# Attention scores over 256 key columns, and a rearranged start, in a streaming encoder layer

## The diff under test

A pair's scores are one matmul per chunk over 256 columns, the 128 high and the 128 low keys side by side, written to two PSUM banks: its own and the first of the two that the values use. ScalarE copies the low half to SBUF, VectorE adds the high half to it there, and masking, maximum and exponentials work on the sum in SBUF. Four dummy matmuls stand before the first query step; the later query pieces are split in halves; the spread of the norm is issued inside the job after the early ones; the split of queries 2 and 3 and of one weight piece moves by a job; two of the four value steps come one or two jobs earlier.

```diff
-WARM = 8
+WARM, WARM_AGAIN = 8, 4
+NORM_AFTER = 2
-SCORE_BANK, TURN_BANK, VALUE_BANK = 4, 5, 6
+TURN_BANK, SCORE_BANK, VALUE_BANK = 4, 5, 6
-SPLIT_BESIDE = {**DRAINED_BESIDE, NORM_JOB: [], NORM_JOB + 1: [3, 1], 5: [], 7: [7, 5]}
+SPLIT_BESIDE = {**DRAINED_BESIDE, NORM_JOB: [], NORM_JOB + 1: [3, 1], 5: [], 8: [5]}
-VALUE_STEPS = [tuple(PAIR_STEPS[s][-1] + n for n in (2, 4, 5)) for s in (1, 3)] + [
+VALUE_STEPS = [tuple(PAIR_STEPS[s][-1] + n for n in steps) for s, steps in ((1, (1, 2, 4)), (3, (0, 1, 3)))] + [
+VALUES_BEFORE_SCORES = [sum(values[0] < step[0] for values in VALUE_STEPS) for step in PAIR_STEPS]
+SCORES_BEFORE_VALUES = [sum(step[0] <= values[0] for step in PAIR_STEPS) for values in VALUE_STEPS]
-LO_FIRST = {0: (0, 1), 1: (1, 4)}
+LO_FIRST = {0: (0, 2), 1: (2, 4)}
...
-    scores_bank = bank[:, SCORE_BANK, :].rearrange("p (c n) -> p c n", n=P)
+    scores_banks = bank[:, SCORE_BANK:VALUE_BANK + 1, :].rearrange("p b (c r n) -> p b c r n", r=2, n=P)
+    pair_probs = probs[:, :, :, :].rearrange("p s (b c) n -> p s b c n", b=2)
...
                     for j in jobs:
                         mm = channel_tile(j, k, tokens)
...
+                    if k == NORM_AFTER:
+                        norm_spread()
...
             def q_step(k):
-                if k == 0:
-                    pe.wait_ge(half_lo_ready, 1)
-                elif k == 1 or k % 2 == 0:
+                if k % 2 == 0:
+                    pe.wait_ge(half_lo_ready, k // 2 + 1)
+                else:
                     pe.wait_ge(wlo_ready, k // 2 + 1)
...
+            def warm(count):
+                for _ in range(count):
+                    nc.tensor.matmul(bank[:, TURN_BANK, 0:P], ident[:, :], ident[:, :], start=True, stop=True)
             def early_jobs():
                 kv_first()
+                warm(WARM_AGAIN)
                 q_step(0)
...
             def scores(s):
...
                 if s:
-                    pe.wait_ge(exp_done, s)
+                    pe.wait_ge(scores_added, s)
...
+                if VALUES_BEFORE_SCORES[s]:
+                    pe.wait_ge(attended, VALUES_BEFORE_SCORES[s])
                 for c in range(NC):
-                    for part in range(2):
-                        mm = nc.tensor.matmul(scores_bank[:, c, :], queries[:, s % 4, c, :],
-                                              keys[:, s % GROUPS, part, c * CHUNK:(c + 2) * CHUNK],
-                                              start=part == 0, stop=part == 1)
+                    mm = nc.tensor.matmul(scores_banks[:, c // 2, c % 2, :, :], queries[:, s % 4, c, :],
+                                          keys[:, s % GROUPS, :, c * CHUNK:(c + 2) * CHUNK], start=True, stop=True)
                 mm.then_inc(scores_done, 1)
...
             def values(i):
...
+                pe.wait_ge(scores_added, SCORES_BEFORE_VALUES[i])
...
                 if j == 0:
                     early_jobs()
-                    norm_spread()
...
+            def copy_low(s):
+                act.wait_ge(scores_done, s + 1)
+                if s >= 2:
+                    act.wait_ge(pT_done, s - 1)
+                A.activation(pair_probs[:, s % 2, :, :, :], scores_banks[:, :, :, 1, :], ACT.Copy).then_inc(low_copied, 1)
             def exponentials(s):
                 act.wait_ge(negm_ready, s + 1)
-                if s >= 2:
-                    act.wait_ge(pT_done, s - 1)
                 for c in range(NC):
-                    A.activation(probs[:, s % 2, c, :], scores_bank[:, c, :], ACT.Exp, bias=negm[:, c:c + 1],
+                    A.activation(probs[:, s % 2, c, :], probs[:, s % 2, c, :], ACT.Exp, bias=negm[:, c:c + 1],
                                  scale=q_scale[:, c:c + 1], accum_out=esum[:, c:c + 1])
...
                 elif k % 2 == 1:
                     split_kv_hi(k // 2 + 1)
-                    split_hi(k // 2)
+                    split_half_hi(k // 2, 0)
+                    split_half_hi(k // 2, 1)
...
+                if j in MAX_AT:
+                    copy_low(MAX_AT[j])
...
             def maxima(s, step):
                 if step == 0:
-                    dve.wait_ge(scores_done, s + 1)
-                    V.tensor_scalar(scores_bank[:, 0, 0:CHUNK], scores_bank[:, 0, 0:CHUNK], halo_mask, None,
+                    dve.wait_ge(low_copied, s + 1)
+                    V.tensor_tensor(pair_probs[:, s % 2, :, :, :], scores_banks[:, :, :, 0, :], pair_probs[:, s % 2, :, :, :],
+                                    ALU.add).then_inc(scores_added, 1)
+                elif step == 1:
+                    dve.wait_ge(scores_added, s + 1)
+                    V.tensor_scalar(probs[:, s % 2, 0, 0:CHUNK], probs[:, s % 2, 0, 0:CHUNK], halo_mask, None,
                                     ALU.add).then_inc(masked, 1)
-                elif step == 1:
                     dve.wait_ge(masked, s + 1)
-                    V.tensor_reduce(mx[:, :], scores_bank, AX.X, ALU.max).then_inc(max_ready, 1)
+                    V.tensor_reduce(mx[:, :], probs[:, s % 2, :, :], AX.X, ALU.max).then_inc(max_ready, 1)
```

More of the change, by code:

```diff
@@ L259, in build_program @@
     uahi_ready, ualo_ready = sem("uahi_ready"), sem("ualo_ready")
-    scores_done, masked, max_ready, top_ready, negm_ready, exp_done = map(
-        sem, ("scores_done", "masked", "max_ready", "top_ready", "negm_ready", "exp_done"))
+    scores_done, low_copied, scores_added, masked, max_ready, top_ready, negm_ready, exp_done = map(
+        sem, ("scores_done", "low_copied", "scores_added", "masked", "max_ready", "top_ready", "negm_ready", "exp_done"))
     den_ready, rden_ready, probs_ready, pT_done, pthi_ready, ptlo_ready = map(
@@ L272, in out_bank @@
         if (t, begin, end) == OUT_PARTS[-1]:
-            return bank[:, SCORE_BANK, 0:end - begin]
+            return bank[:, TURN_BANK, 0:end - begin]
         c = begin // WIDE
@@ L525, in merged_turned @@
                     at = c * WIDE + k * P
-                    mm = nc.tensor.transpose(bank[:, SCORE_BANK + n % 2, k * P:(k + 1) * P],
+                    mm = nc.tensor.transpose(bank[:, TURN_BANK + n % 2, k * P:(k + 1) * P],
                                              merged[:, t, at:at + P], ident[:, :])
@@ L554, in _ @@
             pe.wait_ge(ident_ready, 1)
-            for _ in range(WARM):
-                nc.tensor.matmul(bank[:, TURN_BANK, 0:P], ident[:, :], ident[:, :], start=True, stop=True)
+            warm(WARM)
             for j, (kind, tile, first, n) in enumerate(JOBS):
@@ L628, in _, with split_half_hi @@
             A = nc.scalar
-            def split_half_hi(h):
-                act.wait_ge(half_loaded[h], 16)
-                A.activation(w_hi[:, 0, halves[h]], w_raw[:, 0, halves[h]], ACT.Copy).then_inc((half_hi_ready, whi_ready)[h], 1)
+            def split_half_hi(p, h):
+                if p == 0:
+                    act.wait_ge(half_loaded[h], 16)
+                elif h == 0:
+                    act.wait_ge(raw_loaded[p], 16)
+                A.activation(w_hi[:, p, halves[h]], w_raw[:, p, halves[h]], ACT.Copy).then_inc((half_hi_ready, whi_ready)[h], 1)
             def split_kv_hi(n):
@@ L687, in merged_hi @@
                 A.activation(m_hi[:, c * 4:c * 4 + 4, t * P:(t + 1) * P],
-                             bank[:, SCORE_BANK + n % 2, :].rearrange("p (k n) -> p k n", n=P), ACT.Copy,
+                             bank[:, TURN_BANK + n % 2, :].rearrange("p (k n) -> p k n", n=P), ACT.Copy,
                              scale=0.5).then_inc(mhi_ready, 1)
@@ L752, in _ @@
                     split_kv_hi(k)
-                    split_half_hi(k)
+                    split_half_hi(0, k)
                 elif k % 2 == 1:
                     split_kv_hi(k // 2 + 1)
-                    split_hi(k // 2)
+                    split_half_hi(k // 2, 0)
+                    split_half_hi(k // 2, 1)
                 if k % 2 == 1:
@@ L816, in _, with split_half_lo @@
             V = nc.vector
-            def split_half_lo(h):
-                dve.wait_ge((half_hi_ready, whi_ready)[h], 1)
-                V.tensor_tensor(w_lo[:, 0, halves[h]], w_raw[:, 0, halves[h]], f(w_hi[:, 0, halves[h]]),
+            def split_half_lo(p, h):
+                dve.wait_ge((half_hi_ready, whi_ready)[h], p + 1)
+                V.tensor_tensor(w_lo[:, p, halves[h]], w_raw[:, p, halves[h]], f(w_hi[:, p, halves[h]]),
                                 ALU.subtract).then_inc((half_lo_ready, wlo_ready)[h], 1)
@@ L914, in merged_lo @@
                 V.scalar_tensor_tensor(m_lo[:, c * 4:c * 4 + 4, t * P:(t + 1) * P],
-                                       bank[:, SCORE_BANK + n % 2, :].rearrange("p (k n) -> p k n", n=P), 0.5,
+                                       bank[:, TURN_BANK + n % 2, :].rearrange("p (k n) -> p k n", n=P), 0.5,
                                        f(m_hi[:, c * 4:c * 4 + 4, t * P:(t + 1) * P]), ALU.mult,
@@ L1024, in _ @@
                     split_kv_lo(k)
-                    split_half_lo(k)
```

(4 more changed lines are left out.)

## The program it belongs to

```python
h = rms_norm(x, norm_pre)
proj = h @ w_in      # 1024 -> xa, b, c, z_a, q, k, v, z_b, g_a, g_b
u_a = b_gate * causal_depthwise_conv(c_gate * xa, conv_w) * silu(z_a)
y_a = u_a @ w_proj_a
# attention: 16 query heads, 2 key heads, head size 64, chunks of 64 tokens;
# a query chunk sees its own 64 keys and the 64 before them, and one sink per head
scores = q . k * scale                    # masked where no earlier chunk exists
m = max(max(scores), sink)
p = exp(scores - m)
probs = p / (sum(p) + exp(sink - m))
u_b = (probs @ v) * silu(z_b)
y_b = u_b @ w_proj_b
merged = sigmoid(g_a) * y_a + sigmoid(g_b) * y_b
x = x + rms_norm(merged @ w_out, norm_post)
```

## Where the time went without the edit

| | before |
|---|---|
| time, median of 3 runs | 296.93 us (296.85 to 297.9) |
| the profiled execution's own time | 296.12 us |
| its span, slowest core | 294.6 us |
| TensorE matmul busy | 282.4 us (96%) |
| VectorE busy | 190.6 us (65%) |
| ScalarE busy | 159.6 us (54%) |
| HBM read and written | 174 GB/s over the span |
| granted TensorE clock, 8 to 12 us / 12 to 16 us / 16 to 20 us | 0.79 / 0.78 / 1.00 |

### Its profile

One profiled execution on the slowest core, in us unless ns is written; L12 is line 12 of the kernel. 1 busy time (PEld: TensorE's weight loads), 2 busy tenths in 40 slices (PEclk: granted clock), 3 DMA queues, 4 the chain that ended last, 5 costly groups with the idle time before them and its releaser, 6 DMA issues.

```text
span 294.6 us, 5526 instructions; the slowest of 8 cores (293.9 to 294.6 us)
## 1 busy us (share of the span) xinstructions
PE 282.4 (96%) x1906; PEld 262.7 (89%) x1906; DVE 190.6 (65%) x270; ACT 159.6 (54%) x288; POOL 3.1 (1%) x12
## 2 busy tenths in 40 slices
PE   7699998999999999999999999999989999999992
PEld 6699998999999999999999988888878888888891
DVE  1575888767965656897674777567192768269242
ACT  3776675466383335838535587856844416326020
POOL 1000100000000000000000000000000000000000
PEclk9799999999999999999999999999999999999999
DMA  5998555779938541764744176476256559624021
GB/s 124 303 321 290 175 175 150 210 224 230 320 100 259 168 143 45 239 214 110 252 150 139 49 238 196 162 214 220 70 150 206 154 167 276 188 73 142 1 73 72
DMA packets 15435, 51.50 MB, mean 175 GB/s; under 512 B 1840, under 2 KB 2352, under 8 KB 15408
## 3 DMA queue, kind: packets, MB, share of 16 engines
q1 hardware_dynamic: 15264, 51.12, 56.4%
q10 hardware_dynamic: 144, 0.02, 0.0%
HBM read 50.09 MB, written 1.05 MB: 174 GB/s over the span
## 4 chain that ended last, share of the span: by engine, by line
PE 89%; DVE 3%; DMA 2%; ACT 2%; issue 1%; DVEq 0%; SPq 0%; POOLq 0%; ACTq 0%
PE bank L370 85%; PE bank L490 2%; DMA w_raw<-pieces 2%; DVE w_lo L839 2%; PE bank L503 1%; ACT w_hi L649 1%; PE bank L526 1%; PE bank L536 0%; ACT probs L666 0%; PE bank L544 0%; DVE x_rows L1113 0%; DVE w_lo L821 0%; DVEq L325 0%; ACT w_hi L633 0%; ACT ub_hi L680 0%
## 5 line engine op out<-in xcount | busy, mean ns | idle before, releaser
L649 ACT ACTIVATE w_hi<-w_raw 128x1024 fp32r<-128x1024 f32 x87 | 88.2, 1052 | 71.7 <-PE bank L370 64.6
L370 PE MATMUL bank<-h_hi,w_hi 128*128 128x256 f32 (+1 forms) x384 | 109.9, 286 | 3.6 <-DVE w_lo L821 2.7
L839 DVE TENSOR_TENSOR w_lo<-w_raw,w_hi 128x1024 fp32r<-128x1024 f32 x87 | 103.7, 1219 | 13.4 <-ACT w_hi L649 12.9
L370 PE MATMUL bank<-h_hi,w_lo 128*128 128x256 f32 (+1 forms) x384 | 108.9, 284 | 0.0
L370 PE MATMUL bank<-h_lo,w_hi 128*128 128x256 f32 (+1 forms) x384 | 108.8, 283 | 0.0
L370 PEld LDWEIGHTS bank<-h_hi,w_hi 128*128 128x128 f32 x384 | 73.5, 192 | 4.2 <-issue 4.2
L370 PEld LDWEIGHTS bank<-h_lo,w_hi 128*128 128x128 f32 x384 | 73.6, 192 | 0.0
L370 PEld LDWEIGHTS bank<-h_hi,w_lo 128*128 128x128 f32 x384 | 73.6, 192 | 0.0
L370 PE MATMUL bank<-w_hi,ua_hi 128*128 128x512 f32 (+1 forms) x72 | 26.7, 371 | 0.0
L370 PE MATMUL bank<-w_hi,ua_lo 128*128 128x512 f32 (+1 forms) x72 | 26.4, 366 | 0.0
L370 PE MATMUL bank<-w_lo,ua_hi 128*128 128x512 f32 (+1 forms) x72 | 26.3, 366 | 0.0
(11 more groups left out here) (124 smaller groups left out, 318.7 us busy)
## 6 DMA issues: line engine op xcount, KB each, us to landing
w_raw<-pieces SPq DMA_DIRECT2D x87, 512.0 KB, 4.6
x_rows<-x_own SPq DMA_DIRECT2D x2, 512.0 KB, 7.1
out<-x_rows SPq DMA_DIRECT2D x4, 256.0 KB, 2.6
stage<-x_turned SPq DMA_DIRECT2D x3, 320.0 KB, 8.3
gate_b<-kv_pieces SPq DMA_DIRECT2D x3, 256.0 KB, 8.8
w_raw<-pieces SPq DMA_DIRECT2D x2, 256.0 KB, 6.5
gpost<-norm_post SPq DMA_DIRECT2D x1, 512.0 KB, 8.9
stage<-x_turned SPq DMA_DIRECT2D x2, 160.0 KB, 4.5
```

The costliest lines, as they stand in the source:

```text
L370: mm = nc.tensor.matmul(dst, s, v, start=first and n == 0, stop=last and n == 2, skip_group_check=shared)
L649: A.activation(w_hi[:, p % RING, :], w_raw[:, p % RAW, :], ACT.Copy).then_inc(whi_ready, 1)
L839: V.tensor_tensor(w_lo[:, p % RING, :], w_raw[:, p % RAW, :], f(w_hi[:, p % RING, :]), ALU.subtract).then_inc(wlo_ready, 1)
```

## On the chip

New time over old: 1.0363, so slower.

| | before | after |
|---|---|---|
| time, medians of the first comparison | 297.06 us | 308.08 us |
| ratio to before, 95% interval | | 1.0363 (1.0337 to 1.0389) |
| the profiled execution's own time | 296.12 us | 308.02 us |
| its span, slowest core | 294.6 us | 306.4 us |
| time, medians of the second comparison | 296.74 us | 294.37 us |

The account below looks back on a forecast made before the run. TensorE was taken to bound the kernel through matmul time, rate and few pauses. The sum 296.9 - 2.9 - 1.56 - 0.3 + 0.4 gave 292.5 us; the prediction was 292.6 us, range 291.0 to 295.2.

Parts of the forecast that it names:

- the first pause: TensorE's 2.72 us wait before the first query matmul: four dummies likely keep the clock up, bringing 1.56 us back.
- The scores: Score matmuls on the path: one of 256 columns replaces two of 128, 0.48 instead of 0.84 us per pair, removing 2.9 us.
- the wait that was to lose 0.3 us: TensorE's 0.8 us of waiting for w_lo: moving a query split later may remove it, counted as 0.3 us.
- The 0.4 us charged: Each pair's added ScalarE copy and VectorE addition of 128x512: both engines have idle time, so 0.4 us is added.
- The rival that ended near 302 us: Copy, hand-over and addition delay weight splits 1.2 us per pair, all reaching TensorE, adding 9.6 us; chance of slower 0.06.

Follow-up runs that it names:

- first comparison: The changed kernel with the whole change, against the kernel before: 308.08 us beside 297.06, ratio 1.0363.
- second comparison: The unedited changed kernel run once more, later, beside fresh runs of the kernel before on one chip: 294.37 us beside 296.74, ratio 0.9917.

## Looking back

### Why the prediction was wrong

**The main cause of the measured 308.08 us is a granted clock of 0.81, between TensorE's two levels, on six of the eight cores of the profiled execution, from about 14 to about 173 us.** The four other executions, at 307.87 to 309.59 us, had four or six cores at the same mean clock over the span, 0.90. In the profiled one those cores ended at 305.5 to 306.4 us and the two undisturbed ones, with the same program, at 292.3 and 293.1. In that stretch a matmul of 258 columns started every 0.135 us on a disturbed core and every 0.120 us on an undisturbed one, and core 0 completed 1161 matmuls in 156 us where core 7 completed 1253. The prediction of 292.6 us (291.0 to 295.2) assumed that the clock, once up after the first pause, stays at 1.00 as in the profile before; that is the step that failed. No term of its sum stands for this: nearly all matmuls of that stretch were merely slower.

**Undisturbed, the time falls into the stated range, but not by the sum that led there.** With no core at 0.81, the changed kernel, run again, took 294.37 us against 296.74 before, 2.4 us less where the sum took off 4.4. The scores were sized nearly right; the 1.56 us for the first pause did not reach the end, and the wait that was to lose 0.3 us grew by 1.0 us. That the time lies in the range is in part luck.

**What brings that clock about is open; the change alone does not suffice.** The changed kernel, run again without an edit, showed no 0.81 in four executions. In the later runs, kernels with the four dummies in the pause or ahead of it showed it in none of 25 executions; kernels without them, the kernel before included, in 6 of 52: four of 38 of the kernel before (319 to 331 us), one of ten of the changed kernel without its four dummies (327.36 us) and one of four of the kernel before with the scores alone (325.47 us). Dummies put alone into the kernel before: 296.22 us and a clock of 1.00 on every core. So it also comes without the dummies and without the change, and neither the dummies, nor the full clock in the first query steps, nor the scores bring it about by themselves in most executions. What held it in all five executions of the first comparison is open: the kernel before took 296.85 to 297.9 us in its four executions there, too fast for it, and the changed kernel did not show it when it was run again. The later runs were on two chips, and which chip the first comparison ran on is not on record. That the change makes it likelier under the conditions of that first comparison was not ruled out. Its course was also another one there (160 us, pairs of cores) than in four of the six later cases (all cores of one die, a mean of 0.81 to 0.84 over the whole span); in the other two it came by pairs as well.

The Trainium skill, "TensorE: Matmul & The Clock Gate", Part 1 ("Seeing it yourself"), tells of a peak-current limiter that holds a whole die at 13/16 of the clock, 0.81, once three of its cores run dense matmuls, for as long as they do. The level agrees with the 0.81 here. The rest does not: in the first comparison it came by pairs of cores and, in the profile, ended while the matmuls went on, and the kernel before keeps eight cores busy with mean clocks of 0.988 to 0.997 in its profile. By that rule the kernel before would have been slow as well.

**The scores: right, the term a little large.** The prediction took 0.36 us per pair of heads off, 2.9 us in all. Undisturbed, four matmuls of 256 columns take 0.48 us, as counted. In the chain of waits of the changed kernel, run again, core 2:

```profile
74.50 0.48 PE bank L504 x4
...
102.81 0.47 PE bank L504 x4
```

On this core the whole gain can be read from where the scores stand (columns: shortest, median and longest in ns, start of the first and of the last in us). Kernel before, core 2, span 294.3 us:

```profile
L490 PE MATMUL bank<-keys,queries x64: 222/275/306, 47.3 to 188.1; 128*128 128x128 f32 x64
```

Changed kernel, run again, core 2, span 292.0 us:

```profile
L504 PE MATMUL bank<-keys,queries x32: 278/283/363, 47.4 to 186.1; 128*128 128x256 f32 x32
```

They begin within 0.1 us of each other; from there to the end it is 247.0 us before and 244.6 after, 2.4 us less. The scores put alone into the kernel before, with the banks and value steps that go with them, took 294.56 us against 297.16, a ratio of 0.9915, which is 2.5 us; there all eight cores need 244.3 to 244.7 us from the first score to the end, and 246.5 to 247.0 in the kernel before. The 0.4 us charged for the added ScalarE copy (4.7 us busy) and VectorE sum (5.5 us busy) fits the difference to 2.9. The rival that ended near 302 us, with the weight splits 1.2 us late in each pair, did not come about: with the scores alone the slowest core's waits for those splits sum to 1.2 us behind the start, against 0.8 before.

**The first pause: the mechanism right, its place on the path wrong.** The prediction let 1.56 us come back when the clock holds. The clock did hold, and the 18 matmuls took 2.38 us instead of 3.90, almost the 2.34 that were counted. But the time followed only in part: the dummies put alone into the kernel before took 296.22 us, 0.6 us less, and the scores alone were as fast as the whole change. The profile before could have warned. Its cores 4 and 7 never fell to the lower level in this stretch and ended no earlier. Before, core 4 (span 294.4 us; columns: stretch, length, busy time and instructions of each engine, granted clock, DMA share, GB/s):

```profile
8.00:16.00 8.00, 5.95 (x40) 5.10 (x39) 3.55 (x7) 4.91 (x8) 0.00 (x0) 1.00 0.99 295
16.00:30.00 14.00, 13.05 (x104) 13.09 (x105) 9.96 (x15) 10.43 (x15) 0.46 (x1) 1.00 0.91 301
```

Before, core 0 (span 294.1 us):

```profile
8.00:16.00 8.00, 6.61 (x39) 6.64 (x40) 4.84 (x8) 6.25 (x11) 0.00 (x0) 0.79 1.01 322
16.00:30.00 14.00, 14.00 (x113) 13.87 (x111) 9.96 (x15) 10.12 (x14) 0.86 (x1) 1.00 0.90 296
```

DMA is full in both up to 16 us. From 8 to 16 us the core at full clock completes 40 matmuls and the other 39, and it is busy for less of the time: it stands and waits for split inputs instead. Its first score matmul starts at 47.9 us and that of core 7 at 47.2, those of the six other cores at 47.1 to 47.9. The prediction rested on the rows of one core.

**The wait for w_lo: forecast to shrink, it grew.** The prediction counted 0.3 us off TensorE's 0.8 us wait near 46 us for a weight piece's low part, because a query split moves later. Undisturbed the wait became 1.8 us. The last split that this job needs, and the matmul that waits for it, before (core 3):

```profile
45.77 1.22 DVE L839 TENSOR_TENSOR w_lo<-w_raw,w_hi 128x1024 fp32r<-128x1024 f32 x1
...
47.14 0.36 PE L370 MATMUL bank<-h_hi,w_hi 128*128 128x258 f32 x1 [0.79 <-DVE w_lo L839]
```

and in the changed kernel, run again, core 6:

```profile
44.64 1.23 DVE L862 TENSOR_TENSOR w_lo<-w_raw,w_hi 128x1024 fp32r<-128x1024 f32 x1
...
46.01 0.36 PE L375 MATMUL bank<-h_hi,w_hi 128*128 128x258 f32 x1 [1.81 <-DVE w_lo L862]
```

TensorE is there at 44.20 us (46.01 - 1.81) instead of 46.35 (47.14 - 0.79), 2.15 us earlier; the split ends at 45.87 instead of 46.99, 1.1 us earlier. But the earlier arrival is not what lengthened the wait. With the dummies alone in the kernel before, TensorE is there early too (45.07 us on core 0) and waits as briefly as before:

```profile
45.86 0.36 PE L370 MATMUL bank<-h_hi,w_hi 128*128 128x258 f32 x1 [0.79 <-DVE w_lo L841]
```

In the changed kernel without its four dummies it is there late (46.77 us on core 6) and waits as long as in the changed kernel:

```profile
48.59 0.36 PE L375 MATMUL bank<-h_hi,w_hi 128*128 128x258 f32 x1 [1.82 <-DVE w_lo L862]
```

In every profile without the moved splits and norm spread (the kernel before, and it with the dummies alone or the scores alone) the wait is 0.78 to 0.79 us on all eight cores. In every undisturbed profile with them (the changed kernel, without its four dummies, with all dummies ahead, or with whole query pieces) it is 1.80 to 1.82 us on all eight. So it grew with the moved splits or the moved norm spread. No run separates these two, but the trace speaks for the splits: before (core 3), ScalarE had finished its half of this piece by 40.64 us, and in the changed kernel (core 6) it does it at 43.29 to 44.35 us, behind 1.19 us of query copies.

The longer wait costs about as much again behind it: the clock then fell towards the 1.2 GHz level (0.5) on 14 of the 32 cores of those four profiles, and on none of the 24 cores with the 0.8 us wait. In the changed kernel, run again, the four cores on which it fell (a mean of 0.66 to 0.71 from 45 to 50 us) ended at 292.4 to 293.0 us, the four on which it held at 291.2 to 292.0. That took back what the start had won: over the eight cores the first score came at 47.0 us in the mean, 0.5 us earlier than in the kernel before.

### What to carry to other kernels

Read all cores before pricing a pause: if some core lacks the low clock and ends no earlier, that pause is not on the path. A faster start is worth only what the next wait passes on, and a moved split can lengthen that wait. A pause that grows can cost as much again behind it when the clock falls on some cores. Where cores that run one program differ by several per cent, compare their granted clocks and run the same kernel again before explaining the difference by the change.

### What the runs showed of the hardware

- A granted clock of 0.81 cost these matmuls less than its ratio: 0.135 against 0.120 us per matmul of 258 columns, 12% more time, where 1 / 0.81 would be 23%.
- At a granted clock of 1.00 a score matmul of 128 fp32r columns took 0.105 us in a row (0.84 us for eight), one of 256 columns 0.12 us (0.48 us for four): halving the columns saved little.
- After the same wait of 1.8 us the clock fell on 14 of 32 cores in four profiles and held on the others; after a wait of 0.8 us at the same place it held on all 24 cores of three profiles.
- The exponential of 128x128 took 0.45 us from PSUM before and 0.48 us from SBUF after.
